# A hybrid decoder layer on eight cores: every weight subtraction on VectorE, none on GpSimd, and tables that place each split

## The chip, the cores and the metric

The kernel runs on the 8 NeuronCores of one Trainium2 chip. Each core computes 64 of the 512 positions, and nothing passes between cores. Each core has a matrix engine (TensorE, PE in the profile), a vector engine (VectorE, DVE), an activation engine (ScalarE, ACT), a general engine (GpSimd, POOL) and a queue that starts the DMA transfers here (SyncE, SP). Every engine runs its own program in order and waits on semaphores of the others. The metric is the device time of the slowest core in microseconds (us).

## What is computed

One layer of a decoder trunk for a 512 x 1024 input in float32, cut here to its products and what lies between them:

```python
h = rms_norm(x, norm_mix_g)
q_a, k_a, v_a, q_m, k_m, v_m, o_m, i_m, f_m, g_a, g_m = split(h @ w_in)
y_attn = merge_heads(moba_attention(rope(q_a), rope(k_a), v_a)) @ w_branch_attn        # 8 heads of 64
q_m, k_m = split(silu(causal_dwconv([q_m, k_m])))                                     # width 4
hm = rms_norm(mlstm(q_m, k_m, v_m, i_m + i_bias, f_m + f_bias))                       # 4 heads of 128
y_mlstm = (hm * sigmoid(o_m)) @ w_branch_mlstm
x = x + (sigmoid(g_a) * y_attn + sigmoid(g_m) * y_mlstm) @ w_out
u = causal_dwconv(rms_norm(x, norm_ffn_g) @ w_up)                                     # width 3, 2 x 2816 columns
gate, up = split(u)
x = x + (silu(gate) * up) @ w_down
out = rms_norm(x, norm_final_g)
```

## The kernel before

The weights come as 63 tiles of 128 x 2048 float32 (1 MB each), numbered 0 to 62 in the order in which they are used: `VM`, `KM`, `QM`, `O`, `KA`, `VA`, `QA` (tiles 0 to 13, projections for keys, values and queries), `GM` and `GA` (gates), `BM` and `BA` (branches, 14 to 25), `OUT` (26 to 29), `UP` (30 to 51: 11 units `u` of two tiles each) and `DN` (52 to 62). A tile lands in one of a dozen slots `w_slot`, and a slot is loaded again when the matrix engine has used the tile in it.

To keep float32 accuracy the matrix engine multiplies in three passes with split operands. ScalarE copies each tile to a short form (`split_hi`: `w_hi` from `w_slot`, six buffers), and then a subtraction makes the rest (`lo_half`: `w_lo` = `w_slot` - `w_hi`, written over the slot). The matrix engine waits for both. In the kernel before, the list `BY_POOL` gives 30 of these subtractions to GpSimd and the other 32 whole tiles to VectorE (tile 0 is split in quarters by its own code).

The list `ORDER` sets the order of work on all engines: 32 steps `kv` (keys and values, four steps to a tile), the smaller items between them, the eight attention heads (`score`, `probT`, `pv`) with the gate tiles beside them, then `BA`, `BM`, `mrgT`, `OUT`, `x2T`, the up-projection `UP` with the transposes `uT` that feed the gated unit, and `DN`. Each engine's program goes through `ORDER` and does its share of an item in `consume`. Where a split stands in the programs of ScalarE and VectorE is worked out by rules: `with_upper` holds the upper halves four or six tiles ahead of their use, `with_lower` puts VectorE's subtraction behind them, at most one for an item, and none ahead of the items in `URGENT_ACT` and `URGENT_DVE`. The accumulation banks are dealt in turn by `plan_banks`.

Four places matter below. At step `kv 8` VectorE works out the gate rows of the recurrence in four parts (`gate_rows`, a long chain of small instructions on four partitions), and ScalarE takes their logarithm between parts 1 and 2. `expm` is a small transpose of those rows for which the bank of the output gate `O` has to be emptied by ScalarE. At `UP 0 0` VectorE and ScalarE work out the inverse root of the second normalisation (`rstd2`), by which each unit's result is scaled (`u_sb`) ahead of its transpose. In `uT` ScalarE writes the first tap of the convolution and VectorE adds eight more, and one and two units later come the product with the gate (`ps<-ps,cv`) and the rest of the result (`act_hl`).

## Time and profile before

| | |
|---|---|
| time, median of 3 runs (range) | 335.86 us (335.27 to 337.59) |
| the profiled execution's own time | 335.07 us |
| its span, from the first to the last instruction, slowest core (core 1) | 332.7 us |
| spans of the eight cores | 329.1 to 332.7 us |
| busy, core 1: PE, DVE, ACT, POOL | 285.5, 229.3, 198.2, 177.5 us |
| weight subtractions on POOL | 30, 168.6 us in all |
| weight subtractions on DVE (128 x 2048) | 32, 99.3 us in all |
| upper halves on ACT (128 x 2048) | 62, 116.6 us in all |
| moved by DMA | 72.40 MB, mean 218 GB/s |

The times below are of core 1, counted from the start of its span. Busy times are of one execution. A line `L529` is the subtraction, whichever engine runs it, since one helper writes it.

### The profile page before, as it was taken

To read this page: it belongs to the slowest core of one execution; us is meant where nothing else is said; L and a number is where in the kernel's file an instruction comes from. 1 tells how busy PE (TensorE), PEld (TensorE's weight loads), DVE (VectorE), ACT (ScalarE), POOL (GpSimd) and SP (SyncE) were. 2 spreads that over 40 slices of the span, in tenths; PEclk is the share of its full clock that TensorE was granted. 3 is DMA by queue.
4 is the path that set the end of the run, shared out by engine and by line. 5 is a ranking of instruction groups with operands and counts; after the bars stand their busy time and mean duration, and the time that the engine had idled before them with its cause. 6 is when DMAs were issued, how large, how long until landed. Compare 5 with 4: busy or idle time off the path is not lost.

```text
span 332.3 us, 4615 instructions; the slowest of 8 cores (329.1 to 332.7 us)
## 1 busy us (share of the span) xinstructions
PE 285.5 (86%) x1337; PEld 197.7 (59%) x1337; DVE 229.3 (69%) x369; ACT 198.2 (60%) x277; POOL 177.5 (53%) x49
## 2 busy tenths in 40 slices
PE   4969999296699989999999999894999899849870
PEld 4846877184488778786555756552565555538550
DVE  0667596658827572376543527777999999999984
ACT  3462977412493782155767557666987776748523
POOL 1000040005194519050654538793999999999923
PEclk9998999699879999999999999999899999969977
DMA  7999730863601130794999979999799999960001
GB/s 189 245 345 302 282 126 2 234 271 129 250 2 56 70 126 3 246 348 150 329 302 342 382 206 267 340 337 355 267 345 313 322 335 346 291 227 0 0 0 32
DMA packets 11446, 72.40 MB, mean 218 GB/s; under 512 B 1557, under 2 KB 1685, under 8 KB 3231
## 3 DMA queue, kind: packets, MB, share of 16 engines
q1 hardware_dynamic: 10991, 72.01, 65.4%
q10 hardware_dynamic: 432, 0.11, 0.3%
q8 instruction: 11, 0.18, 0.2%
q14 instruction: 12, 0.10, 0.1%
HBM read 71.59 MB, written 0.26 MB: 216 GB/s over the span
## 4 chain that ended last, share of the span: by engine, by line
PE 41%; issue 24%; DVE 13%; POOL 8%; ACT 7%; DMA 4%; SPq 1%; POOLq 1%; DVEq 0%; ACTq 0%
POOL w_lo L529 8%; PE ps L1293 7%; PE ps L1294 7%; PE ps L1295 7%; PE ps L1323 4%; PE ps L1328 4%; PE ps L1324 4%; DMA x_win<-xT 4%; DVE w_lo L529 3%; ACT w_hi L634 3%; PE ps L1547 2%; DVE cacc L1044 2%; DVE nrm L1212 1%; ACT ps L716 1%; PE ps L1457 1%
## 5 line engine op out<-in xcount | busy, mean ns | idle before, releaser
L529 POOL TENSOR_TENSOR w_lo<-w_slot,w_hi 128x2048 fp32r<-128x2048 f32 x30 | 168.6, 5647 | 102.4 <-ACT w_hi L634 102.4
L634 ACT ACTIVATE w_hi<-w_slot 128x2048 fp32r<-128x2048 f32 x62 | 116.6, 1919 | 15.4 <-PE ps L1295 6.5
L529 DVE TENSOR_TENSOR w_lo<-w_slot,w_hi 128x2048 fp32r<-128x2048 f32 x32 | 99.3, 3110 | 7.6 <-ACT w_hi L634 5.7
L1323 PE MATMUL ps<-w_hi,h_hi 128*66 128x512 f32 x136 | 54.8, 403 | 7.1 <-POOL w_lo L529 4.0
L1324 PE MATMUL ps<-w_lo,h_hi 128*66 128x512 f32 x136 | 54.3, 400 | 0.0
L1328 PE MATMUL ps<-w_hi,h_lo 128*66 128x512 f32 x136 | 37.3, 396 | 0.0
L1293 PE MATMUL ps<-hT_hi,w_hi 128*128 128x512 f32 x64 | 27.2, 425 | 6.2 <-DVE w_lo L529 6.1
L1323 PEld LDWEIGHTS ps<-w_hi,h_hi 128*66 128x66 f32 x136 | 18.8, 138 | 19.8 <-issue 9.0
L1294 PE MATMUL ps<-hT_lo,w_hi 128*128 128x512 f32 x64 | 26.6, 416 | 0.0
L1295 PE MATMUL ps<-hT_hi,w_lo 128*128 128x512 f32 x64 | 26.5, 413 | 0.0
L1328 PEld LDWEIGHTS ps<-w_hi,h_lo 128*66 128x66 f32 x136 | 18.6, 138 | 12.8 <-issue 0.6
L1324 PEld LDWEIGHTS ps<-w_lo,h_hi 128*66 128x66 f32 x136 | 18.9, 139 | 11.6 <-issue 0.6
L1293 PE MATMUL ps<-w_hi,hT_hi 128*128 128x512 f32 x48 | 19.4, 403 | 0.9 <-DVEq L1006 0.9
L1234 DVE SCALAR_TENSOR_TENSOR cv<-ps,par,cv 128x64 f32<-128x64 f32 x88 | 18.8, 274 | 1.1
L1294 PE MATMUL ps<-w_lo,hT_hi 128*128 128x512 f32 x48 | 18.8, 392 | 0.0
L1293 PEld LDWEIGHTS ps<-hT_hi,w_hi 128*128 128x128 f32 x64 | 13.0, 203 | 9.7 <-issue 6.7
L1295 PE MATMUL ps<-w_hi,hT_lo 128*128 128x512 f32 x48 | 18.7, 390 | 0.0
L1547 PE MATMUL ps<-w_hi,act_hl 128*128 128x512 f32 x44 | 14.0, 442 | 5.3 <-DVEq L1250 5.3
L816 ACT ACTIVATE cv<-ps,par 128x64 f32<-128x64 f32 x44 | 10.2, 317 | 13.9 <-DVE ps L1242 13.9
L1547 PE MATMUL ps<-w_lo,act_hl 128*128 128x512 f32 x44 | 14.0, 442 | 3.0 <-POOL w_lo L529 3.0
L596 POOL CAST mask_b<-mask_f 66x512 bf16<-66x512 f32 x1 | 0.6, 607 | 28.9 <-DMA mask_f<-key_mask 28.9
L1295 PEld LDWEIGHTS ps<-hT_hi,w_lo 128*128 128x128 f32 x64 | 13.0, 202 | 3.1
(269 smaller groups left out, 443.9 us busy)
## 6 DMA issues: line engine op xcount, KB each, us to landing
w_slot<-w SPq DMA_DIRECT2D x62, 1024.0 KB, 9.2
xt<-x_tok SPq DMA_DIRECT2D x1, 2048.0 KB, 20.1
x_win<-xT SPq DMA_DIRECT2D x4, 256.0 KB, 5.6
w_slot<-w SPq DMA_DIRECT2D x4, 256.0 KB, 5.8
x_win<-xT SPq DMA_DIRECT2D x1, 1024.0 KB, 12.8
wif<-w_if SPq DMA_DIRECT2D x1, 272.0 KB, 12.4
x_own<-x_own SPq DMA_DIRECT2D x1, 264.0 KB
x<-x_own SPq DMA_DIRECT2D x1, 264.0 KB
```

The source lines that it names most:

```text
L529: eng.tensor_tensor(lo(n), raw(n), hi(n).bitcast(F32), ALU.subtract).then_inc(done, 1)
L634: act.activation(hi(n), raw(n), ACT.Copy).then_inc(hi_ready, 1)
L816: ins = act.activation(cv[:, u % 2, t, :], T(tag, 4, NQ)[:, t, HALO:], ACT.Copy, scale=par[:, c:c + 1])
L1044: ins = dve.scalar_tensor_tensor(a[:, sh:], B(tag)[:, 0:WIN - sh], tap_m(TAPS_M - 1 - sh, MH + m), a[:, sh:], ALU.mult, ALU.add)
L1234: ins = dve.scalar_tensor_tensor(cv[:, u % 2, t, :], T(tag, 4, NQ)[:, t, HALO - sh:NQ - sh], par[:, c:c + 1], cv[:, u % 2, t, :], ALU.mult ...
L1293: pe.matmul(dst, l_hi, r_hi, start=start, stop=False)
L1294: pe.matmul(dst, l_hi, r_lo, start=False, stop=False)
L1295: return pe.matmul(dst, l_lo, r_hi, start=False, stop=stop)
L1323: pe.matmul(dst, hi(k), wh[:, k, :], start=first and k == 0, stop=False)
L1324: pe.matmul(dst, hi(k), wl[:, k, :], start=False, stop=False)
L1328: ins = pe.matmul(dst, lo(k), wh[:, k, :], start=False, stop=last and k == KC - 1)
L1547: ins = pe.matmul(B(("DN", n)), act_hl[:, f, :, :].rearrange("p a c -> p (a c)"), wv[part][:, 2 * j + n, :], start=(f == 0 and part == 0), ...
```

## The change

No subtraction is left on GpSimd: `BY_POOL` is empty. The rules that placed the splits are gone, and two tables take their place, one number for each of the tiles 4 to 62: `UPPER_AT` for ScalarE and `LOWER_AT` for VectorE. Both programs call `here()` ahead of each item and at some points inside items (between the parts of the gate rows, in the second `num`, in `UP 0 0`, ahead of the gated unit's later steps), and the call writes the splits whose number is the count of calls so far. The transposes `uT` stand two units behind `UP` instead of one. The banks of the late items are fixed by role: `UP` alternates between two, `uT` goes round four. The scaling of `u_sb` moves from VectorE to ScalarE, with three buffers instead of two, and `rstd2` is worked out in fewer steps. A start of VectorE's list of 59 numbers stands for the tables here:

```diff
-          ("OUT", 0, 1), ("x2T", 0), ("OUT", 1, 1), ("x2T", 1), ("UP", 0, 0), ("UP", 1, 0), ("UP", 0, 1), ("UP", 1, 1),
-          ("uT", 0)]
+          ("OUT", 0, 1), ("x2T", 0), ("OUT", 1, 1), ("x2T", 1), ("UP", 0, 0), ("UP", 1, 0), ("UP", 0, 1), ("UP", 1, 1)]
 for _u in range(2, NU):
-    ORDER += [("UP", _u, 0), ("UP", _u, 1), ("uT", _u - 1)]
-ORDER += [("DN", 0), ("uT", NU - 1)] + [("DN", _c) for _c in range(1, NU)]
+    ORDER += [("UP", _u, 0), ("UP", _u, 1), ("uT", _u - 2)]
+ORDER += [("DN", 0), ("uT", NU - 2), ("DN", 1), ("uT", NU - 1)] + [("DN", _c) for _c in range(2, NU)]
...
-BY_POOL = [n for n, load in enumerate(LOADS) if 7 < n < len(LOADS) - 2 and (
-    n < LOAD_AT[("GM", 0, 0)] or load == ("UP", 1, 0) or n % 2 == 0 and load != ("UP", 0, 0))]
+BY_POOL = []
...
+LOWER_AT = [13, 14, 17, 21, 21, 26, 26, 43, 43, 43, 45, 47, 53, 56, 57, 57, 67, 71, 75, 75, 80, 83, 88, 89, 91,
...
+def tiles_at(place, at):
+
+    return [n for n in range(LEAD, len(LOADS)) if at[n - LEAD] == place]
...
+        elif name == "UP":
+            if item[2] == 0:
+                use(item[:2], item[1] % 2)
+        elif name == "uT":
+            use(item, 2 + item[1] % 4)
...
                 if item == ("UP", 0, 0):
                     act.wait_ge(ss2_ready, 1)
-                    act.activation(nrm[0:NQ, 1, 0:1], nrm[0:NQ, 0, 2:3], ACT.Sqrt, scale=1.0 / D,
-                                   bias=eps[0:NQ, :]).then_inc(root_ready, 1)
+                    act.activation(nrm[0:NQ, 1, 0:1], nrm[0:NQ, 0, 1:2], ACT.Sqrt, scale=1.0 / D,
+                                   bias=nrm[0:NQ, 0, 2:3]).then_inc(root_ready, 1)
                     act.activation(dummy[:, 0:1], eps[:, :], ACT.Silu)
+                if name == "UP" and item[2]:
+                    u = item[1]
+                    wait_full(act, tag)
+                    if u == 0:
+                        act.wait_ge(rstd2_ready, 1)
+                    if u >= 3:
+                        wait_full(act, ("uT", u - 3))
+                    act.activation(u_sb[u % 3][:, :], B(tag)[0:NQ, :], ACT.Copy, scale=rstd2).then_inc(freesem(tag), 1)
...
+            places = itertools.count(1)
+
+            def here():
+
+                for n in tiles_at(next(places), LOWER_AT):
+                    if n in BY_VECTOR:
+                        split_lo(n)
...
                         for part in range(4):
+                            if part:
+                                here()
                             gate_rows(part)
...
-                    dve.wait_ge(x2_sq, 2)
-                    dve.tensor_tensor(nrm[0:NQ, 0, 2:3], nrm[0:NQ, 0, 0:1], nrm[0:NQ, 0, 1:2], ALU.add).then_inc(ss2_ready, 1)
+                    sums, mean, minus_half = nrm[0:NQ, 0, 0:2], nrm[0:NQ, 0, 2:3], nrm[0:NQ, 0, 3:4]
+                    here()
+                    dve.wait_ge(x2_sq, 1)
+                    link(dve.tensor_scalar(mean, sums[:, 0:1], 1.0 / D, EPS, ALU.mult, ALU.add))
+                    link(dve.tensor_scalar(minus_half, sums[:, 0:1], -0.5 / D, -0.5 * EPS, ALU.mult, ALU.add))
                     dve.wait_ge(x2_sq, 2)
...
-                    dve.tensor_scalar(u_sb[:, u % 2, :], B(tag)[0:NQ, :], rstd2, None, ALU.mult).then_inc(freesem(tag), 1)
...
-            for item, splits in with_lower():
-                if item[0] != "DN":
-                    consume(item)
-                for n in splits:
-                    split_lo(n)
-                if item[0] == "DN":
-                    consume(item)
+            for item in ORDER:
+                here()
+                consume(item)
+            here()
```

What this moves is seen in VectorE's program. The first place is the gate rows at `kv 8`. Before, they run through without a split (their last ten instructions; L971 is the end of part 2, L975 the start of part 3), and tile 5 follows them; the subtractions of tiles 3 and 4 stand ahead of the first part, which these rows no longer show:

```order
L969 TENSOR_TENSOR rows<-rows,valid_s 4x512
L971 SCALAR_TENSOR_TENSOR rows<-ones_r,rows 4x128 x4
L975 TENSOR_TENSOR rows<-rows 4x512
L976 COPY carry<-rows 4x1
L978 TENSOR_TENSOR carry<-carry,rows 4x1 x2
L981 TENSOR_SCALAR rows<-rows,carry 4x128 x3
L983 SCALAR_TENSOR_TENSOR rows<-ones_r,carry,rows 4x512
L985 TENSOR_SCALAR nm<-rows 4x66
L986 TENSOR_TENSOR nm<-nm,rows 4x66
L529 TENSOR_TENSOR w_lo_153<-w_slot_141,w_hi_46 128x2048
```

In the changed kernel, from the end of part 1 (L969) to the start of part 3 (L979); the subtraction is line L512 there:

```order
L968 TENSOR_TENSOR rows<-rows,valid_s 4x512
L969 TENSOR_TENSOR rows<-rows,pen 4x512
L512 TENSOR_TENSOR w_lo_159<-w_slot_147,w_hi_50 128x2048
L972 SCALAR_TENSOR_TENSOR rows<-rows 4x512
L973 TENSOR_TENSOR rows<-rows,valid_s 4x512
L975 SCALAR_TENSOR_TENSOR rows<-ones_r,rows 4x128 x4
L512 TENSOR_TENSOR w_lo_155<-w_slot_143,w_hi_46 128x2048
L979 TENSOR_TENSOR rows<-rows 4x512
```

Tile 4 has moved into the gap between parts 1 and 2, tile 5 from behind part 3 to ahead of it, and only tile 3 is left ahead of the chain.

The second place is the start of the up-projection on VectorE, from the second half of the residual (`x`) to the inverse root. Before:

```order
L1194 SCALAR_TENSOR_TENSOR x_78<-ps,x_78 66x512
L1197 NO_OP
L1201 TENSOR_TENSOR ps<-ps,par 128x264
L1205 TENSOR_TENSOR h_lo<-ps,h_hi 128x264
L1208 NO_OP
L529 TENSOR_TENSOR w_lo_161<-w_slot_149,w_hi_47 128x2048
L1212 TENSOR_TENSOR nrm<-nrm 66x1
L868 TENSOR_SCALAR nrm<-nrm 66x1
```

In the changed kernel:

```order
L1200 SCALAR_TENSOR_TENSOR x_80<-ps,x_80 66x512
L1203 NO_OP
L512 TENSOR_TENSOR w_lo_161<-w_slot_149,w_hi_51 128x2048
L512 TENSOR_TENSOR w_lo_163<-w_slot_151,w_hi_47 128x2048
L1207 TENSOR_TENSOR ps<-ps,par 128x264
L1211 TENSOR_TENSOR h_lo<-ps,h_hi 128x264
L1214 NO_OP
L512 TENSOR_TENSOR w_lo_157<-w_slot_145,w_hi_48 128x2048
L1220 TENSOR_SCALAR nrm<-nrm 66x1
```

Tiles 32 and 33 now stand ahead of the work on `x2T 1`, and tile 34 ahead of the inverse root, where one subtraction (tile 33) stood before; tiles 35 to 39 follow the inverse root in a row.

The third place is a unit of the up-projection in its steady course on VectorE. Before:

```order
L1234 SCALAR_TENSOR_TENSOR cv<-ps,par,cv 128x64 x8
L1242 TENSOR_TENSOR ps<-ps,cv 128x128
L1247 TENSOR_TENSOR act_hl<-ps,act_hl 128x2x64
L1250 NO_OP
L1222 TENSOR_SCALAR u_sb<-ps,nrm 66x512
L529 TENSOR_TENSOR w_lo_159<-w_slot_147,w_hi_46 128x2048
```

In the changed kernel (units of one and of two subtractions take turns about the gated unit's steps):

```order
L1241 SCALAR_TENSOR_TENSOR cv<-ps,par,cv 128x64 x8
L1250 TENSOR_TENSOR ps<-ps,cv 128x128
L1256 TENSOR_TENSOR act_hl<-ps,act_hl 128x2x64
L1259 NO_OP
L512 TENSOR_TENSOR w_lo_164<-w_slot_152,w_hi_49 128x2048
L512 TENSOR_TENSOR w_lo_165<-w_slot_153,w_hi_50 128x2048
```

The scaling of `u_sb` is gone from VectorE, and the subtraction that GpSimd did for the unit has come in its place.

## Rows read from the trace of the kernel before

**Rows 1.** Windows: engines' busy time and instructions, clock, DMA share, GB/s

```profile
core 1: us, PE busy (x) PEld busy (x) DVE busy (x) ACT busy (x) POOL busy (x), PEclk, DMA share, GB/s
160.00:180.00 20.00, 20.00 (x112) 11.35 (x113) 8.26 (x8) 14.73 (x20) 11.65 (x3) 1.00 1.00 317
260.00:280.00 20.00, 18.05 (x86) 10.82 (x85) 18.67 (x37) 14.75 (x25) 20.00 (x4) 1.00 1.00 337
```

**Rows 2.** The page's chain that ended last, shares of the span by line

```profile
POOL w_lo L529 8%; PE ps L1293 7%; PE ps L1294 7%; PE ps L1295 7%; PE ps L1323 4%; PE ps L1328 4%; PE ps L1324 4%; DMA x_win<-xT 4%; DVE w_lo L529 3%; ACT w_hi L634 3%; PE ps L1547 2%; DVE cacc L1044 2%; DVE nrm L1212 1%; ACT ps L716 1%; PE ps L1457 1%
```

**Rows 3.** That chain in order of time: start us, us, what

```profile
271.38 0.71 POOL w_lo L529
...
278.00 0.75 POOL w_lo L529
...
317.83 6.45 PE ps L1547 x20
```

**Rows 4.** The subtraction's line: count, duration ns min/median/max, first and last start

```profile
L529 DVE TENSOR_TENSOR w_lo<-w_slot,w_hi x32: 2273/2586/5567, 23.5 to 319.8; 128x2048 fp32r<-128x2048 f32 x32
L529 POOL TENSOR_TENSOR w_lo<-w_slot,w_hi x30: 4591/5422/6727, 76.0 to 311.1; 128x2048 fp32r<-128x2048 f32 x30
```

**Rows 5.** Groups by line and shape, 240 to 290 us: busy, mean | idle before

```profile
L529 POOL TENSOR_TENSOR w_lo<-w_slot,w_hi 128x2048 fp32r<-128x2048 f32 x8 | 53.2, 6687 | 0.0
...
L816 ACT ACTIVATE cv<-ps,par 128x64 f32<-128x64 f32 x32 | 7.4, 316 | 11.8 <-DVE ps L1242 11.8
```

**Rows 6.** Timeline of DVE, one gated unit: start us, us, what, idle before

```profile
260.22 1.85 DVE L1234 SCALAR_TENSOR_TENSOR cv<-ps,par,cv 128x64 f32<-128x64 f32 x8
...
262.80 0.75 DVE L1222 TENSOR_SCALAR u_sb<-ps,nrm 66x512 f32<-66x512 f32 x1 [0.34 <-DVE act_hl L1247]
```

**Rows 7.** Timeline of DVE from the gate rows to the first key convolution

```profile
42.20 5.09 DVE L529 TENSOR_TENSOR w_lo<-w_slot,w_hi 128x2048 fp32r<-128x2048 f32 x2 [0.27 <-DVE trig L902]
...
54.02 0.68 DVE L968 SCALAR_TENSOR_TENSOR rows<-rows 4x512 f32<-4x512 f32 x1 [2.05 <-ACT rows L693]
...
61.17 2.27 DVE L529 TENSOR_TENSOR w_lo<-w_slot,w_hi 128x2048 fp32r<-128x2048 f32 x1
69.16 0.70 DVE L1039 TENSOR_TENSOR ps<-ps,rstdF 128x512 f32<-128x512 f32 x1 [5.71 <-PE ps L1295]
...
73.21 2.28 DVE L529 TENSOR_TENSOR w_lo<-w_slot,w_hi 128x2048 fp32r<-128x2048 f32 x1
```

**Rows 8.** Timeline of PE: second tile of QM, and first matmuls behind three waits

```profile
49.03 0.40 PE L1323 MATMUL ps<-w_hi,hT_hi 128*69 128x512 f32 x1
63.59 0.77 PE L1293 MATMUL ps<-hT_hi,w_hi 128*128 128x512 f32 x1 [6.09 <-DVE w_lo L529]
83.19 0.66 PE L1323 MATMUL ps<-w_hi,h_hi 128*66 128x512 f32 x1 [2.90 <-DVE w_lo L529]
90.38 0.18 PE L1475 MATMUL ps<-ident,nm 4*66 4x4 f32 x1 [1.54 <-ACT osig L769]
```

**Rows 9.** Window behind the longest of these waits, columns as in Rows 1

```profile
64.00:68.00 4.00, 4.00 (x11) 3.03 (x10) 0.00 (x0) 1.16 (x1) 0.00 (x0) 0.50 1.02 299
```

**Rows 10.** Timeline of POOL at the start of the up-projection

```profile
210.01 17.84 POOL L529 TENSOR_TENSOR w_lo<-w_slot,w_hi 128x2048 fp32r<-128x2048 f32 x3 [2.20 <-ACT w_hi L634]
```

**Rows 11.** Timeline of DVE at the start of the up-projection

```profile
215.41 0.69 DVE L1194 SCALAR_TENSOR_TENSOR x<-ps,x 66x512 f32<-66x512 f32 x1 [0.39 <-PE ps L1328]
...
223.31 4.55 DVE L1212 TENSOR_TENSOR nrm<-nrm 66x1 f32<-66x1 f32 x1
...
231.42 2.28 DVE L529 TENSOR_TENSOR w_lo<-w_slot,w_hi 128x2048 fp32r<-128x2048 f32 x1
233.62 0.74 DVE L1222 TENSOR_SCALAR u_sb<-ps,nrm 66x512 f32<-66x512 f32 x1
```

**Rows 12.** Timeline there: the inverse root's table load (ACT) and the first transposes (PE)

```profile
227.95 1.28 ACT L805 ACT_TABLE_LOAD   x1 [6.49 <-DVE nrm L1212]
...
231.75 0.67 PE L1335 MATMUL ps<-ident,u_sb 66*128 66x66 f32 x4 [4.65 <-DVE u_sb L1222]
```

**Rows 13.** Timeline of DVE: its last two subtractions

```profile
314.51 7.54 DVE L529 TENSOR_TENSOR w_lo<-w_slot,w_hi 128x2048 fp32r<-128x2048 f32 x2 [0.27 <-DVE act_hl L1247]
```

More of the change, by code:

```diff
@@ L15 @@
+import itertools
 from contextlib import ExitStack
@@ L157 @@
 FIRST_HALF, VALUES = LOAD_AT[(KV[-1], 0, 0)], LOAD_AT[(KV[-1], 0, 1)]
[L162 to L163 removed]
+BY_POOL = []
 BY_VECTOR = [n for n in range(len(LOADS)) if n not in BY_POOL]
[L166 to L201 removed]
+UPPER_AT = [11, 12, 16, 16, 17, 18, 22, 36, 36, 36, 39, 41, 48, 50, 51, 51, 53, 54, 63, 64, 68, 72, 84, 85, 85,
+            87, 91, 91, 92, 92, 93, 96, 97, 100, 100, 102, 104, 104, 106, 106, 111, 114, 114, 119, 122, 124,
+            124, 128, 128, 128, 130, 133, 138, 138, 148, 151, 151, 152, 156]
+LOWER_AT = [13, 14, 17, 21, 21, 26, 26, 43, 43, 43, 45, 47, 53, 56, 57, 57, 67, 71, 75, 75, 80, 83, 88, 89, 91,
+            94, 95, 96, 100, 100, 102, 103, 103, 106, 106, 106, 109, 111, 111, 113, 120, 120, 125, 130, 130,
+            132, 133, 135, 139, 142, 142, 147, 152, 152, 156, 159, 160, 164, 164]
+def tiles_at(place, at):
+    return [n for n in range(LEAD, len(LOADS)) if at[n - LEAD] == place]
+MLSTM_DONE, ANGLES_DONE = -1, -2
 def lo_count(n):
@@ L314, in build @@
         act_hl = place("act_hl", [P, NF, 2, OWN], F32R, at_a)
-        u_sb = place("u_sb", [NQ, 2, BW], F32, at_a + NF * 2 * OWN * 4)
+        at_u = at_a + NF * 2 * OWN * 4
         at_m = region(max(SLOT + NT * MH * (MD + 1) * 4, SLOT + 8 * TR))
@@ L335, in build @@
         at_p = region(4 * WIN * 4)
+        u_sb = [place(f"u_sb{i}", [NQ, BW], F32, a) for i, a in enumerate((at_u, at_u + BW * 4, at_r + D * 4))]
         prob = place("prob", [NQ, 4, WIN], F32, at_p)
@@ L634, in split_hi @@
                 act.activation(hi(n), raw(n), ACT.Copy).then_inc(hi_ready, 1)
+            places = itertools.count(1)
+            def here():
+                for n in tiles_at(next(places), UPPER_AT):
+                    split_hi(n)
             act.wait_ge(par_loaded, 16)
@@ L847, in consume @@
                     act.activation(out_sb[:, BW:], x3g[:, BW:], ACT.Copy, scale=nrm[0:OWN, 5, 1:2]).then_inc(out_ready, 1)
-            for item, splits in with_upper():
-                if item[0] != "DN":
-                    consume(item)
-                for n in splits:
-                    split_hi(n)
-                if item[0] == "DN":
-                    consume(item)
+            for item in ORDER:
+                here()
+                consume(item)
+            here()
         @block.vector
@@ L864, in split_lo, with here @@
                 lo_half(dve, n, lo_ready)
+            places = itertools.count(1)
+            def here():
+                for n in tiles_at(next(places), LOWER_AT):
+                    if n in BY_VECTOR:
+                        split_lo(n)
             def newton(v, y, t, sums, r, n):
@@ L1034, in consume @@
                         for part in range(4):
+                            if part:
+                                here()
                             gate_rows(part)
@@ L1142, in consume @@
                     if e:
+                        here()
                         v, y, t = nrm[0:NQ, 2, :], nrm[0:NQ, 3, :], nrm[0:NQ, 6, :]
@@ L1239, in consume @@
                 if 0 <= late - 1 < NU:
+                    here()
                     v = late - 1
@@ L1244, in consume @@
                 if 0 <= late - 2 < NU:
+                    here()
                     v = late - 2
@@ L1279, in consume @@
                     dve.tensor_scalar(out_sb[:, 0:BW], x3g[:, 0:BW], y, None, ALU.mult).then_inc(out_ready, 1)
-            for item, splits in with_lower():
-                if item[0] != "DN":
-                    consume(item)
-                for n in splits:
-                    split_lo(n)
-                if item[0] == "DN":
-                    consume(item)
+            for item in ORDER:
+                here()
+                consume(item)
+            here()
         @block.tensor
@@ L1529, in _ @@
                     wait_freed(pe, ("UP", item[1]))
-                    transposes(tag, u_sb[:, item[1] % 2, :], NQ)
+                    transposes(tag, u_sb[item[1] % 3], NQ)
                 if name == "DN":
```

44 lines of the change are left out of this document (10 added, 34 removed).

## The prediction

> **What bounds the kernel now.** I read the windows first. In the attention stage PE is busy for all 20 of 20 us while DVE works 8.26 and POOL 11.65; in the up-projection POOL is busy for all 20, DVE for 18.67, PE for 18.05, and the DMA share is 1.00 in both [rows 1]. So no single engine bounds the kernel, and a change of the subtractions is worth what the stages before and after the attention give. The page's chain puts GpSimd's subtraction first of all lines, with 8% [rows 2], and in order of time it shows where: in the up-projection each unit ends in a wait for POOL, 6.62 us apart (271.38 to 278.00) [rows 3]. The groups agree: 8 subtractions of 6687 ns on POOL, with no idle time before them [rows 5]. That is not POOL's own speed: its fastest took 4591 ns, and DVE's took 2273 ns at best but 2586 in the median [rows 4]. The two slow each other down. With POOL idle, DVE took 2.28 us for one and was free for the next instruction after 2.20 (231.42 to 233.62) [rows 11]. So a pair of tiles costs 6.62 us on two engines and would cost 4.40 on DVE alone.
>
> Two other places stand on the path. Ahead of the keys' second tile PE waits 6.09 us for a subtraction of DVE, which starts at 61.17 because the whole chain of gate rows is ahead of it [rows 7, 8]. And at the start of the up-projection a DVE instruction on 66 x 1 elements takes 4.55 us and ends, at 227.86, where three subtractions of POOL end, at 227.85 [rows 10, 11]; behind it PE waits 4.65 us [rows 12].
>
> That last pair of rows shows DVE held until GpSimd is done. The Trainium skill (SBUF — State Buffer, "Who interferes with whom") has the rule: a VectorE instruction with two SBUF inputs and a GpSimd instruction that reads SBUF exclude each other, and the later one waits for the other's end. The trace agrees here; by that rule a pair of subtractions would cost the sum of both alone, 4.59 + 2.27 = 6.86 us [rows 4], and the measured 6.62 is what my sum goes by.
>
> **Early: gate rows to the recurrence.** Times are those of the trace before. Before, tiles 3 and 4 (42.20 to 47.29) stand ahead of the gate chain [rows 7]. Afterwards only tile 3 does, so the chain starts 2.6 us sooner, at 44.7. Tile 4 falls behind part 1, into the 2.05 us for which DVE waited for ACT's logarithm [rows 7], and is done at about 51.8 instead of 47.3. PE wants it at 49.03 [rows 8]: a new wait of 2.8 us, nearly as long as the one of 2.90 behind which a matmul took 0.66 us instead of 0.40 [rows 8]; I add 1.6 us for eight matmuls at 0.43 instead of 0.23 us apart. Tile 5 is done at about 57, before part 3. PE reached its use at 57.5 (63.59 less 6.09) and now reaches it at 57.5 + 2.8 + 1.6 = 61.9, without a wait. So the 6.09 us become 4.4, but behind them the clock was 0.50, the lower of the two levels (1.2 of 2.4 GHz) [rows 9], and the first step of 12 matmuls took 5.6 us, to 69.16 [rows 7], instead of 2.8. Now it ends at 64.7, 4.4 us sooner.
>
> From there the path is DVE's: two convolutions of 4.05 us (69.16 to 73.21 [rows 7]), about 1.0 for the key's last step (an estimate: one more instruction of 0.70 and its end), two subtractions of 2.2 (tiles 7 and 8; 8 was POOL's), a third convolution: 64.7 + 4.05 + 4.05 + 1.0 + 4.5 + 4.05 = 82.4. ACT's tanh and, queued behind it, the output gate add some 1.5 (an estimate: two instructions of that size), and PE gets to `expm` at 83.9, where it was 90.38 [rows 8]. **Gain 6.5 us.** The bounds: 8.1 if PE keeps the higher clock in the new wait and nothing else is late; 3.0 if a split of ACT or DVE stands 3.5 us longer in this chain, about what one subtraction and the clock behind a wait cost.
>
> **Middle: keys to the residual, 90 to 215.** PE is full [rows 1], so nothing is gained, the shift is only handed on. What hides the tiles that come over from POOL is DVE's idle time: 8.26 us of 20 are used, and three or four subtractions in 20 us add 7 to 9. Followed through the new order with these durations, tiles 11 to 13 (moved behind three products of the recurrence) are ready 1 to 6 us ahead of PE, and the tightest step (`mrgT 0`) has 0.3 us to spare; both are estimates. Cover gone costs 2.3 us for each tile that is late. I take 0. The transfers follow PE's use of the slots, so they shift with it; they are at share 1.00 [rows 1], and I count no gain from them. The L1212 kind of block is gone from DVE here too, off the path.
>
> **Late: from the second half of the residual to the end.** Here DVE becomes the bound, and I add up all its work from 216.4 (215.41 + 0.69 + 0.27 to the next) [rows 11]:
> - tiles 32 to 62, 31 subtractions by 2.20 [rows 11]: 68.2 us;
> - the second `x2T`, two instructions under 0.7 and a wait for ACT between them, by estimate 1.7 us;
> - the inverse root: the 4.55 us block is gone, what stays is ACT's table load of 1.28 [rows 12], and its root and six small instructions, by estimate 2.0: 3.3 us;
> - 11 gated units, each 2.58 us from its first tap to where `u_sb` began (260.22 to 262.80, with the 0.34 us wait) [rows 6]; `u_sb` itself, 0.75, has gone to ACT, which was idle for 11.8 us in 50, or 1.6 in a unit [rows 5]: 28.6 us.
>
> That ends at 216.4 + 68.2 + 1.7 + 3.3 + 28.6 = 318.2, where the last subtraction ended at 322.05 [rows 13]. PE's last matmuls end 2.2 us behind it as before (324.28 [rows 3]). **Gain 3.9 us.** The transposes' lag of two, the third buffer and the fixed banks take away PE's wait for `u_sb` before it goes on; since DVE is later than PE by then, I price them at nothing. Note what the sum says: a steady unit costs DVE 2 x 2.20 + 2.58 = 6.98 us, more than the 6.62 of before; the gain comes from the root (4.6) and from the last eleven tiles (2.2 to 2.6 each, where pairs cost 6.62). PE was busy 18.05 of 20 us [rows 1], 6.0 in a unit of 6.62, and ACT 14.75, 4.9 in a unit and 5.6 with the scaling, so neither is later. Bounds: 8 if the waits inside the units (0.34 each) and the one for the root vanish; -4 if each unit waits 0.7 us more for ACT, which now has the scaling in its queue ahead of the taps.
>
> **A rule against it.** GpSimd's 20 of 20 busy us beside DVE's 18.67 [rows 1] were work that DVE now takes on top of its own, and it fills up. The Trainium skill (Perfetto Trace Analysis, "Optimizing Scalar/DVE Operations") says that where VectorE is saturated some of its work may be worth giving to ScalarE or even GpSimd, and in the same place that the port shared with GpSimd may make that useless. By its first half the up-projection should lose: 11 units x (6.98 - 6.62) = 4 us, which is in my sum; by its second half the tail gains, as above.
>
> **Sum.** 6.5 + 3.9 = 10.4 us off the profiled execution's 335.07 is 324.7; the median of the runs is 0.8 higher, so I predict **325.5 us**.
>
> **Rivals.**
> 1. The queue eats the early gain. All of DVE's splits are now in one program, each ahead of something. A subtraction whose upper half or tile is late holds the score maxima or the gated unit behind it, and PE waits 2.3 us and then runs 1.6 behind. Two such places (7.8 us) leave 333.3, within 1%. For it: 0.3 us of slack at `mrgT 0`, and ACT's splits wait for buffers that PE has to free. Against: in 160 to 180 DVE is idle 11.7 us of 20 [rows 1]. The Trainium skill (TensorE: Matmul & The Clock Gate, "Architectural detail: the array is 16× 32×32, not 1× 128×128") says it of the queues: ScalarE and VectorE run strictly in order.
> 2. Slower: DVE's subtraction stays dear. If its 2586 ns in the median [rows 4] come from the DMA's writes or ACT's reads and not from GpSimd, the late sum grows by 31 x (s - 2.20): with s = 2.59 the time is 337.6; the early gain is gone from s = 2.54, and 1% is lost from 2.65. With the mean of 3.10 (99.3 us by 32) it is 353. Against it: the one at 231.42 took 2.28 while the DMA was at full share.
> 3. More than forecast: PE keeps its clock in the new wait (1.6 us more) and the units overlap better (4 more): 320.
> 4. The change doesn't do what it says: POOL's program would still hold subtractions. Its new order holds none, so I give this nothing.
>
> **Chances.** About 1% (3.4 us) is what a measurement of this kernel can tell from no change. Forecast, 321 to 330: 0.56. Rival 3, below 321: 0.14. Rival 1, half in the faster part (330 to 332.5) and half within 1%: 0.24. Rival 2: 0.06. Faster by over 1%: 0.56 + 0.14 + 0.12 = 0.82; within 1%: 0.12; slower: 0.06. The range leaves out 0.06 below and 0.14 above: 317.5 to 333.
>
> **What would show it.** Right: POOL's subtractions gone and all of DVE's (128 x 2048) at 2.27 to 2.30 us; a new PE wait of 2 to 3 us at the second tile of `QM`, none ahead of the key's second tile; `expm` at 84 and the first `score` 6 to 7 us earlier; PE without waits to the residual; no small DVE instruction over 0.5 us at the inverse root; units 7.0 us apart, and PE waiting for DVE's subtraction in the last third. Wrong: a wait of PE for DVE between 90 and 215, subtractions above 2.4 us, or units over 7.3 us apart, which says that ACT's queue has become the bound.

## The result, and the profile after

The changed kernel takes **324.45 us** in the median (323.46 to 326.04, 4 runs), the kernel before 335.58 us beside it (335.27 to 337.59); the ratio is **0.966, 95% interval 0.961 to 0.972**. The forecast was 325.5 us in 317.5 to 333. Executions in which one die took over 1% longer at a lower granted clock, or that took over 1.5% more than the kernel's fastest, are left out of every median here and below. The profiled execution took 323.46 us; its slowest core is core 7 (span 321.9 us), but rows are compared below on core 1 (320.8 us), the core of the rows before.

Three views of core 1 first: all subtractions of line `L512` (before: [rows 4]), two stretches (columns as in [rows 1]), and PE's waits.

```profile
engine op xcount: duration ns min/median/max, first and last start us, forms
L512 DVE TENSOR_TENSOR w_lo<-w_slot,w_hi x62: 2273/2285/2295, 23.3 to 308.2; 128x2048 fp32r<-128x2048 f32 x62
```

```profile
160.00:180.00 20.00, 20.00 (x118) 11.51 (x117) 12.68 (x10) 14.76 (x25) 0.00 (x0) 1.00 0.99 329
260.00:280.00 20.00, 16.92 (x80) 10.29 (x80) 19.15 (x36) 19.12 (x34) 0.00 (x0) 1.00 1.00 346
```

```profile
engine line waited for: us in total, times, longest us
PE ps L1341 <- DVEq L1259: 6.3, 2, 5.4
PE ps L1329 <- DVE w_lo L512: 5.2, 4, 3.2
PE ps L1553 <- DVE w_lo L512: 3.7, 3, 2.6
PE ps L1481 <- ACT osig L759: 3.3, 1, 3.3
```

All 62 subtractions are VectorE's, and the slowest took 2295 ns, beside a DMA share of 1.00: the 2586 ns in the median of before was GpSimd's doing, not the DMA's. In the attention stage DVE went from 8.26 to 12.68 us of 20 and PE stayed full. In the up-projection DVE is busy for 19.15 of 20, and it is what PE waits for (`L1259` is VectorE's report that a `uT` bank is free). ScalarE is nearly as full in these 20 us, 19.12 where it was 14.75: it now scales `u_sb`, and eight upper halves fall into them instead of seven. From 216 to 311 us VectorE is busy for 87.6 of 95 us and ScalarE for 73.7.

Where the time went, by milestones of core 1 (first matmul of each):

| | before | after | sooner by |
|---|---|---|---|
| `expm` | 90.38 | 84.20 | 6.2 |
| first `mscore` | 120.59 | 114.08 | 6.5 |
| first `x2T` | 213.01 | 205.84 | 7.2 |
| last subtraction ends | 322.05 | 310.46 | 11.6 |
| last matmul ends | 324.27 | 312.23 | 12.0 |

So on core 1 6.5 us come from the early stage, 0.7 in the middle, 4.4 from the late stage and 0.4 behind it. Core 1 is not every core: in the median of the eight, the first `mscore` comes 5.5 us sooner (119.65 to 114.12) and the last matmul 11.1 us (323.31 to 312.25). Behind `mscore` all cores agree, with 5.3 to 5.6 us.

The early wait is where the forecast put it. PE on core 1, at the second tile of `QM`:

```profile
51.82 0.47 PE L1329 MATMUL ps<-w_hi,hT_hi 128*69 128x512 f32 x1 [3.16 <-DVE w_lo L512]
52.09 0.63 PE L1330 MATMUL ps<-w_lo,hT_hi 128*69 128x512 f32 x1
52.52 0.63 PE L1329 MATMUL ps<-w_hi,hT_hi 128*69 128x512 f32 x1
```

The same place on core 7, and the granted clock (the third column from the right) behind the wait, of core 1 and then of core 7:

```profile
54.74 0.42 PE L1329 MATMUL ps<-w_hi,hT_hi 128*69 128x512 f32 x1 [3.30 <-DVE w_lo L512]
55.00 0.40 PE L1330 MATMUL ps<-w_lo,hT_hi 128*69 128x512 f32 x1
55.23 0.40 PE L1329 MATMUL ps<-w_hi,hT_hi 128*69 128x512 f32 x1
```

```profile
52.00:54.00 2.00, 2.00 (x6) 0.51 0.00 0
```

```profile
55.00:57.00 2.00, 2.00 (x10) 1.00 0.00 0
```

Behind 3.16 us without work the matmuls follow at 0.43 us and the clock is 0.51, the lower of the two levels (1.2 of 2.4 GHz); behind 3.30 us they follow at 0.23 with the full clock. On the eight cores this wait lasts 2.1 to 3.3 us. The matmuls behind it follow at 0.43 us from the second on for cores 0, 1 and 3 (waits of 2.32, 3.16 and 3.27 us) and at first at 0.23 for the other five (2.10 to 3.30 us). So the length of this wait alone does not tell whether the clock falls.

In the late stage there is no blocked small instruction any more, where [rows 11] had one of 4.55 us. DVE on core 1, the inverse root and then one unit (before: [rows 6]):

```profile
217.54 0.14 DVE L1220 TENSOR_SCALAR nrm<-nrm 66x1 f32<-66x1 f32 x1
217.79 0.15 DVE L1221 TENSOR_SCALAR nrm<-nrm 66x1 f32<-66x1 f32 x1
218.11 0.21 DVE L1224 TENSOR_SCALAR nrm<-nrm 66x1 f32<-66x1 f32 x1 [0.18 <-DVE nrm L1221]
220.09 0.16 DVE L1227 RECIPROCAL nrm<-nrm 66x1 f32<-66x1 f32 x1 [1.77 <-ACT nrm L795]
...
262.82 1.81 DVE L1241 SCALAR_TENSOR_TENSOR cv<-ps,par,cv 128x64 f32<-128x64 f32 x8
264.55 0.29 DVE L1250 TENSOR_TENSOR ps<-ps,cv 128x128 f32<-128x128 f32 x1
264.75 2.28 DVE L512 TENSOR_TENSOR w_lo<-w_slot,w_hi 128x2048 fp32r<-128x2048 f32 x1
266.94 0.28 DVE L1256 TENSOR_TENSOR act_hl<-ps,act_hl 128x128 fp32r<-128x128 f32 x1
267.50 4.50 DVE L512 TENSOR_TENSOR w_lo<-w_slot,w_hi 128x2048 fp32r<-128x2048 f32 x2 [0.27 <-DVE act_hl L1256]
```

From 209 us on VectorE waits for ScalarE at the root (1.8 us) and once for 0.6 us in the second `x2T`; nearly everything else is work, or the short gap (0.27 us here, 0.69 at most) that follows its own last instruction of a unit.

### The profile page after: what moved, and what is told of

Its sections match the earlier page's. It is cut to its first block, busy times and chain, and to the rows that moved or that the text cites. A ratio compares the mean times of both kernels' runs of the same rounds, so it can differ in the third digit from the quotient of the medians.

```text
span 321.9 us, 4615 instructions; the slowest of 8 cores (319.3 to 321.9 us)
## 1 busy us (share of the span) xinstructions
PE 282.9 (88%) x1337; PEld 195.4 (61%) x1337; DVE 254.6 (79%) x388; ACT 205.4 (64%) x288; POOL 8.6 (3%) x19
## 4 chain that ended last, share of the span: by engine, by line
PE 34%; DVE 29%; issue 19%; DMA 7%; ACT 6%; SPq 3%; DVEq 1%; POOLq 1%; ACTq 0%; POOL 0%
DVE w_lo L512 13%; DMA x_own<-x_own 7%; DVE cv L1241 5%; PE ps L1299 5%; PE ps L1334 5%; PE ps L1300 5%; PE ps L1329 5%; PE ps L1301 4%; PE ps L1330 4%; DVE cacc L1050 2%; ACT ps L706 1%; ACT xt L647 1%; SPq L533 1%; PE ps L1341 1%; PE ps L1463 1%
## 5 line engine op out<-in xcount | busy, mean ns | idle before, releaser
L512 DVE TENSOR_TENSOR w_lo<-w_slot,w_hi 128x2048 fp32r<-128x2048 f32 x62 | 139.9, 2285 | 5.4 <-DVE act_hl L1256 2.1
L1330 PE MATMUL ps<-w_lo,h_hi 128*66 128x512 f32 x136 | 53.5, 393 | 0.0
L1299 PE MATMUL ps<-hT_hi,w_hi 128*128 128x512 f32 x64 | 26.4, 412 | 1.1 <-ACT vm L670 1.0
L1330 PEld LDWEIGHTS ps<-w_lo,h_hi 128*66 128x66 f32 x136 | 18.6, 137 | 11.1
L916 DVE SCALAR_TENSOR_TENSOR hT_lo<-x_win,par,hT_hi 128x512 fp32r<-128x512 f32 x8 | 5.7, 750 | 11.4 <-ACT hT_hi L632 11.3
L1300 PEld LDWEIGHTS ps<-hT_lo,w_hi 128*128 128x128 f32 x64 | 12.6, 197 | 2.8
L1553 PEld LDWEIGHTS ps<-w_lo,act_hl 128*128 128x128 f32 x44 | 8.8, 211 | 7.9 <-issue 6.2
```

The lines of the kernel that those rows point to most:

```text
L512: eng.tensor_tensor(lo(n), raw(n), hi(n).bitcast(F32), ALU.subtract).then_inc(done, 1)
L916: dve.scalar_tensor_tensor(hT_lo[:, k, :], x_win[:, k, :], par[:, PAR_G1 + k:PAR_G1 + k + 1], hT_hi[:, k, :].bitcast(F32), ALU.mult, ALU.s ...
L1299: pe.matmul(dst, l_hi, r_hi, start=start, stop=False)
L1300: pe.matmul(dst, l_hi, r_lo, start=False, stop=False)
L1330: pe.matmul(dst, hi(k), wl[:, k, :], start=False, stop=False)
L1553: ins = pe.matmul(B(("DN", n)), act_hl[:, f, :, :].rearrange("p a c -> p (a c)"), wv[part][:, 2 * j + n, :], start=(f == 0 and part == 0), ...
```

## The experiments

My theory going in: the early gain is one of places in the tables, and the late gain is VectorE's own sum (31 subtractions at 2.20, 11 units at 2.58), which GpSimd no longer disturbs. The rivals: the engine does not matter and the tables, buffers and lag did it; or the engine alone did it.

Twelve kernels ran. The start differs between cores and chips by some us (in usb_dve the eight cores reach `expm` between 78.3 and 90.8 us). So the table also gives a stretch that leaves the start out: from the first matmul of `mscore` to the end of PE's last, in the profile, on the core named. In the changed kernel it is 198.1 or 198.2 us on all eight cores. The edited kernels vary more: 206.1 to 208.4 in late_pool, 214.9 to 217.7 in rules_dve, 207.1 to 208.6 in usb_dve, 202.0 to 203.5 in lag_one. The stretch tells the late edits; the early ones are in the ratio.

| run | median us | kernel before beside it | ratio, 95% interval | stretch us (core) |
|---|---|---|---|---|
| kernel before | 335.58 | | 1 | 203.7 (1) |
| the change | 324.45 | 335.58 | 0.966, 0.961 to 0.972 | 198.1 (1), 198.1 (7) |
| late_pool | 334.98 | 336.66 | 0.994, 0.990 to 0.998 | 208.4 (3) |
| mid_pool | 328.07 | 336.66 | 0.973, 0.966 to 0.980 | 200.0 (5) |
| early_old | 329.35 | 336.66 | 0.977, 0.969 to 0.984 | 198.1 (1) |
| rules_dve | 358.65 | 336.66 | 1.064, 1.056 to 1.073 | 217.5 (4) |
| usb_dve | 334.70 | 336.88 | 0.994, 0.988 to 0.999 | 208.3 (1) |
| lag_one | 331.09 | 336.88 | 0.986, 0.976 to 0.995 | 203.5 (0) |
| pool_reads | 339.77 (one run) | 336.88 | none | 212.6 (2) |
| pool_writes | 326.83 (two runs) | 336.88 | 0.970, 0.960 to 0.979 | 198.1 (2) |
| after_again | 324.77 (two runs) | 338.03 | 0.961, 0.956 to 0.966 | 198.1 (0) |
| no_drain | 321.89 | 338.03 | 0.953, 0.948 to 0.958 | 193.6 (0) |
| early_new | 322.45 | 338.03 | 0.954, 0.950 to 0.958 | 198.1 (0) |
| both | 317.89 | 338.03 | 0.942, 0.938 to 0.947 | 193.7 (0) |

### late_pool: half of the late tiles back on GpSimd

```diff
-BY_POOL = []
+BY_POOL = list(range(32, 61, 2))
```

> The changed kernel, but the even tiles from 32 to 60 (15 of the 31 late ones) are subtracted by GpSimd again; tables, banks, lag and the scaling on ScalarE stay. My theory: the late gain is VectorE's own sum (31 x 2.20 us), and two engines that subtract hold each other up. GpSimd then needs 15 x 6.69 = 100 us from about 207, as before the change, so its last tile comes at 310 to 314 instead of 308 and VectorE's subtractions take 2.5 us or more in the median: 328 to 331 us, 4 to 6 more than the changed kernel's 324.45. Rival: the tables, the third buffer and the lag make the gain, and the engine does not matter: 323 to 326, with VectorE much less busy.

Slower than expected: the stretch grows by 10.3 us (8.0 on the core where it grows least), and the whole by the ratio of the two ratios, 0.994 / 0.966, some 2.9%. Four instructions on core 3 show how; the first two rows are GpSimd's (the second row holds two subtractions run together, the first of them the row above), the third is VectorE's.

```profile
204.02 5.49 POOL L512 TENSOR_TENSOR w_lo<-w_slot,w_hi 128x2048 fp32r<-128x2048 f32 x1 [159.91 <-ACT w_hi L617]
204.02 12.04 POOL L512 TENSOR_TENSOR w_lo<-w_slot,w_hi 128x2048 fp32r<-128x2048 f32 x2 [159.91 <-ACT w_hi L617]
...
205.31 6.36 DVE L512 TENSOR_TENSOR w_lo<-w_slot,w_hi 128x2048 fp32r<-128x2048 f32 x1
```

GpSimd's first ends at 204.02 + 5.49 = 209.51. VectorE's begins at 205.31 and ends at 211.67, 2.2 us behind that, about what it takes alone. GpSimd's second ends at 204.02 + 12.04 = 216.06, which is 211.67 plus 4.4. Each stands until the other has nearly finished, so a pair costs almost the sum: 6.55 us from one end of GpSimd's to the next, where 4.59 and 2.20 alone make 6.79. VectorE's 17 subtractions from 204 us on took 4.4 us in the median. PE then waits 4.4 us for VectorE's `x` at the first `x2T`, where it waited 0.4 in the changed kernel. The engine matters in this stage, by twice what I gave it: I had counted GpSimd's queue, and not that a VectorE which stands is late with its short steps too, as with this `x`.

### mid_pool: half of the middle tiles back on GpSimd

```diff
-BY_POOL = []
+BY_POOL = list(range(10, 30, 2))
```

> The changed kernel, but the even tiles from 10 to 28 (10 tiles, from the keys to the output projection) are subtracted by GpSimd again. My theory: PE is full there and VectorE half idle, so the engine changes nothing: 323.5 to 326 us, with no new wait of PE between 90 and 205. Rival: the engine matters everywhere, because a subtraction on GpSimd takes 4.6 to 6.7 us and holds VectorE's short steps: 327 or more, with PE waiting for a subtraction in that stretch.

Between the two: the median lies in the rival's range, but the kernel before was 1.1 us slower beside this run, and the ratio's interval overlaps the changed kernel's, so the times alone don't decide. The stretch does: it is 199.9 or 200.0 us on all eight cores, 1.9 more. Against the expectation PE has two new waits, both for a short step of VectorE and not for a subtraction. Core 5:

```profile
PE ps L1341 <- DVE ga L1187: 0.9, 1, 0.9
PE ps L1299 <- DVE qT_lo L1073: 0.5, 1, 0.5
```

"PE is full, so the engine changes nothing" is nearly true: what it misses is that a VectorE held by GpSimd is late with its own small steps, which is the half of the rival that held.

### early_old: tiles 4 and 5 at their old places

```diff
-LOWER_AT = [13, 14, 17, ...
+LOWER_AT = [11, 15, 17, ...
```

> The changed kernel with two numbers of the table put back: tile 4 is subtracted ahead of the gate chain and tile 5 behind it, as before the change. My theory: the 3.2 us wait of PE at the second tile of QM goes, but at the second tile of the keys a wait of 5 to 6 us comes back with the half clock behind it; the first mLSTM key step ends some 4 us later (69 instead of 64.8), expm starts at 88 to 90 instead of 84.2, and nothing later makes it up: 328 to 331 us. Rival: between 160 and 280 the DMA's share is 1.00, so the later stages run at the pace of the transfers and swallow an early shift: 324 to 326.

Nearly as expected. PE's wait at the keys' second tile is back (core 1, the latest of the eight):

```profile
PE ps L1299 <- DVE w_lo L512: 6.2, 1, 6.2
```

`expm` starts at 91.97 there and between 86.0 and 89.3 on the other cores; the median of the eight is 88.3, where the changed kernel has 84.4. The stretch behind is 198.1 us as in the changed kernel (200.4 on cores 4 and 5, at a mean granted clock of 0.91 and 0.92), and the median is 329.35. The rival, that a stage at full DMA share swallows an early shift, falls: nothing is made up. The intervals of the two ratios still touch (0.969 and 0.972), so it is the rows that part the two kernels. Two numbers of a table carry some 4 us of the early gain, 1.1% by the ratios; the rest of it, 1 to 2 us, lies in places that were not put back.

### rules_dve: the engine alone

```diff
-BY_POOL = [n for n, load in enumerate(LOADS) if 7 < n < ...
+BY_POOL = []
...
-        splits = [] if before_urgent(at, URGENT_DVE) else ready[:1]
+        splits = [] if before_urgent(at, URGENT_DVE) else ready[:2]
```

The edit is to the kernel before.

> The kernel before, with VectorE subtracting every tile and GpSimd none, and nothing else of the change: the old rules place the splits (VectorE may take two at a time instead of one), the scaling of u_sb stays on VectorE, the transposes lag one unit. My theory: the early gain is one of places, so it is absent; in the late part VectorE's sum has 11 x 0.67 = 7.4 us of scaling on top of my 101.8, which takes the late gain away: 333 to 342 us, no better than the 335.58 of before. Rival: the engine alone makes the late gain: 329 to 332.

Both theories miss: it is 6.4% slower than before, 17 us beyond my upper end. The steady unit is as my sum has it. DVE on core 4, from one first tap to the next:

```profile
283.69 1.81 DVE L1233 SCALAR_TENSOR_TENSOR cv<-ps,par,cv 128x64 f32<-128x64 f32 x8
285.42 0.29 DVE L1241 TENSOR_TENSOR ps<-ps,cv 128x128 f32<-128x128 f32 x1
285.62 0.28 DVE L1246 TENSOR_TENSOR act_hl<-ps,act_hl 128x128 fp32r<-128x128 f32 x1
286.24 0.75 DVE L1221 TENSOR_SCALAR u_sb<-ps,nrm 66x512 f32<-66x512 f32 x1 [0.34 <-DVE act_hl L1246]
286.90 4.48 DVE L528 TENSOR_TENSOR w_lo<-w_slot,w_hi 128x2048 fp32r<-128x2048 f32 x2
291.31 0.85 DVE L1233 SCALAR_TENSOR_TENSOR cv<-ps,par,cv 128x64 f32<-128x64 f32 x4
```

291.31 less 283.69 is 7.62 us, my 6.98 plus 0.67 of scaling; a unit took 6.62 before. Ten units make 10 of the 13.8 us by which the stretch is longer (217.5 against 203.7). Another 6.8 us go between `expm` and the first `mscore` (37.0 us, before 30.2). On all eight cores it takes 35.9 to 37.0 us now and took 29.2 to 30.3. There VectorE now has four subtractions among the steps of the recurrence and of the keys, where before GpSimd had three and VectorE none, and PE waits 2.1 us at `cosT` for a step of ScalarE and 3.1 at a key step for a bank that VectorE frees. That the subtractions cause these two waits is read from their order, and was not tried apart. The choice of engine, alone, loses.

### usb_dve: the scaling back on VectorE

```diff
-                    act.activation(u_sb[u % 3][:, :], B(tag)[0:NQ, :], ACT.Copy, scale=rstd2).then_inc(freesem(tag), 1)
+                    dve.tensor_scalar(u_sb[u % 3][:, :], B(tag)[0:NQ, :], rstd2, None, ALU.mult).then_inc(freesem(tag), 1)
```

The waits around the line move with it.

> The changed kernel with one step moved back: the scaling of u_sb (66 x 512, once in each of 11 units) is done by VectorE instead of ScalarE; three buffers, banks, lag and tables stay. My theory: VectorE is the bound from 209 us to the end, so its sum grows by 11 x 0.67 = 7.4 us and the time with it: 330 to 333 us. Rival: the first six units are 5.8 us apart in PE's rows, so VectorE has room there and only the last five scalings count: 326 to 328.

The theory holds and is 3 us short: the stretch grows by 10.2 us (9.0 to 10.5 over the cores), and the median lies above my 330 to 333. VectorE on core 1, the group of the scaling:

```profile
L1229 DVE TENSOR_SCALAR u_sb<-ps,nrm 66x512 f32<-66x512 f32 x11 | 8.1, 744 | 3.3 <-PE ps L1334 1.9 <-DVE act_hl L1256 1.4
```

Besides its own time it brings 3.3 us of waits into VectorE's program. That VectorE has room in the first six units falls.

### lag_one: transposes one unit behind

```diff
-    ORDER += [("UP", _u, 0), ("UP", _u, 1), ("uT", _u - 2)]
+    ORDER += [("UP", _u, 0), ("UP", _u, 1), ("uT", _u - 1)]
```

The first and the last lines of that part of the list follow.

> The changed kernel with the transposes one unit behind the up-projection instead of two, everything else as it is (the third buffer is then not needed). My theory: VectorE's sum stays the same, and PE, which is earlier than VectorE, only loses time that it would wait anyway: 323.5 to 326.5 us, though PE then waits for u_sb in every unit. Rival: the lag is what keeps PE at work; a wait of about 1 us in each of 11 units makes it 328 or more.

My theory falls: the stretch is 203.5 us, 5.4 longer, as long as before the change. But the rival's wait, for `u_sb` in each unit, is not what the rows show. PE's waits on core 0, and then VectorE's, both from 200 us on:

```profile
PE ps L1342 <- DVEq L1260: 9.8, 4, 3.5
...
PE ps L1342 <- ACT u_sb L806: 1.5, 1, 1.5
```

```profile
DVE ps L1251 <- ACT ps L824: 3.4, 2, 1.9
DVE cv L1242 <- ACT cv L815: 2.6, 3, 1.2
```

PE stands 9.8 us at transposes whose bank VectorE has not yet freed, and VectorE stands 6.0 us for ScalarE's gate and first tap. In the changed kernel VectorE has none of these 6.0 us. Late transposes do not explain them: by the profile ScalarE waits for no transpose between 200 and 312 us. Most of these 6.0 us go to work that stands behind upper halves in ScalarE's program. Core 0, at the longest of these waits:

```profile
240.77 0.93 ACT L815 ACTIVATE cv<-ps,par 128x64 f32<-128x64 f32 x4 [4.56 <-DVE ps L1251]
241.57 3.73 ACT L618 ACTIVATE w_hi<-w_slot 128x2048 fp32r<-128x2048 f32 x2
245.18 0.29 ACT L824 ACTIVATE ps<-cv 128x128 f32<-128x128 f32 x1
...
245.57 0.30 DVE L1251 TENSOR_TENSOR ps<-ps,cv 128x128 f32<-128x128 f32 x1 [1.95 <-ACT ps L824]
```

Two upper halves (3.73 us) stand between a first tap and the gate that VectorE wants. This happens twice here, and both of VectorE's waits for the gate (3.4 us) are behind such a pair. ScalarE's upper halves also wait longer for PE, 7.6 us instead of 1.8. In the changed kernel the gate follows its first tap at once, but for one unit with a single upper half between. The places in the tables count calls, and a lag of one moves the calls against the tables, on both engines. So the 5.4 us are the price of the lag together with the displaced splits. What the lag alone costs, with tables fitted to it, was not tried.

### pool_reads and pool_writes: the contention by itself

```diff
-            for n in BY_POOL:
-                lo_half(pool, n, lo_ready_pool)
+            for n in range(22):
+                link(pool.tensor_tensor(spare, again, again, ALU.subtract))
```

For the second kernel the loop is 40 times `pool.memset(spare, 0.0)`. `spare` is the idle `probT`, `again` the identity, repeated.

> The changed kernel, and GpSimd is given work that nobody uses: from the second transposes of x2 on, 22 subtractions on 128 x 768 elements, both inputs from SBUF, one after the other. It prices the contention by itself. My theory: VectorE's instruction with two SBUF inputs and GpSimd's exclude each other, so some 22 x 1.7 us of GpSimd's work is added to VectorE's sum almost in full: single subtractions of VectorE take 3 us and more while it lasts, and the time is 340 us or more. Rival: they only share bandwidth, VectorE's subtractions grow from 2.28 to some 2.6 us: 326 to 332.

> As the run before, but GpSimd's unused work is 40 memsets of 128 x 768 elements, which write SBUF and read nothing. My theory: what excludes VectorE is GpSimd's reading, so nothing happens: VectorE's subtractions stay at 2.28 us and the time at 323.5 to 326. Rival: any use of SBUF by GpSimd holds VectorE: subtractions above 2.5 us while it lasts, and 330 us or more.

Reads cost 14.5 us (stretch 212.6), writes nothing (198.1). Consecutive instructions of the first, on core 2, GpSimd, VectorE, GpSimd:

```profile
224.88 1.47 POOL L594 TENSOR_TENSOR probT<-ident 128x768 f32<-128x768 f32 x1
...
225.05 3.44 DVE L512 TENSOR_TENSOR w_lo<-w_slot,w_hi 128x2048 fp32r<-128x2048 f32 x1
...
226.49 3.33 POOL L594 TENSOR_TENSOR probT<-ident 128x768 f32<-128x768 f32 x1
```

Undisturbed, GpSimd's takes 1.47 us and VectorE's 2.28. VectorE's, begun at 225.05, ends 2.14 us after GpSimd's end at 226.35; GpSimd's next ends at 229.82, 1.3 after that. They take turns. The whole is 339.77 us, just under my 340. GpSimd's 22 take 22 x 1.47 = 32 us alone, but only 13 subtractions of VectorE run beside them, each 1.1 us longer (3.37 in the mean); the taps are not held (274 ns each, 277 in the changed kernel). So 14.5 us of the 32 reach the stretch, not "almost in full". The kernel with the memsets took 326.83 us, 0.8 above my range, but its stretch is 198.1 us on all eight cores. Beside the 40 memsets the subtractions stay at 2284 ns in the median:

```profile
225.84 8.88 DVE L512 TENSOR_TENSOR w_lo<-w_slot,w_hi 128x2048 fp32r<-128x2048 f32 x4
...
226.10 8.48 POOL L594 MEMSET probT<- 128x768 f32 x10
```

Four subtractions in 8.88 us, 2.2 each, with ten memsets beside them. The Trainium skill (SBUF — State Buffer, "Who interferes with whom") says just this, that a GpSimd instruction which only writes SBUF does not contend with a VectorE instruction that has two SBUF inputs; the trace agrees.

### after_again, no_drain, early_new, both: what the theory is good for

If VectorE's sum is the bound, a wait inside it is worth its length, and the early wait at `QM` could be had too.

```diff
-                    dve.wait_ge(act_ready, v + 1)
-                    dve.nop().then_inc(freesem(("uT", v)), 1)
...
-                wait_bank(pe, tag)
+                if tag[0] == "uT" and tag[1] >= 4:
+                    pe.wait_ge(act_ready, tag[1] - 3)
+                else:
+                    wait_bank(pe, tag)
```

That is `no_drain`; `early_new` is three numbers for VectorE and two for ScalarE:

```diff
-UPPER_AT = [11, 12, 16, ...
+UPPER_AT = [10, 11, 16, ...
-LOWER_AT = [13, 14, 17, 21, 21, ...
+LOWER_AT = [11, 13, 17, 21, 22, ...
```

> The changed kernel once more, unaltered, so that the next three are compared with it on the same chip. Expected: 324 to 329 us, and 228.0 us from the first matmul of expm to PE's last matmul, as on both cores that were read of its first profile (227.9 to 228.0).

> The changed kernel with one kind of wait taken off VectorE: behind each unit's last subtraction (L1256) VectorE waited for that instruction's own end to report the PSUM bank free; now PE waits for the end itself, and VectorE goes on. In the changed kernel the gaps behind these 11 instructions add up to 3.44 us. My theory: VectorE's sum is the bound from 209 us on, so the time falls by about those 3.4 us: 224.3 to 225.5 us from expm to the last matmul instead of 228.0. Rival: since the lag of one unit showed that PE and VectorE also hold each other by the banks, the sum alone is not the bound and the gain is under 1 us.

> The changed kernel with other places for the early splits alone: VectorE takes tile 4 ahead of the gate chain, tile 5 where it waits for the logarithm (both upper halves a place sooner on ScalarE), and tile 8 behind the third key convolution instead of ahead of it. My theory: PE's wait of 3.2 us at QM goes and none comes at the keys' second tile; then VectorE's chain of convolutions sets the time of expm, which comes 2 to 3.5 us sooner, and the gain is handed on: 1.5 to 3.5 us off the whole. Rival: the chain starts later by a whole subtraction, the convolutions with it, and nothing is gained or 1 us is lost.

> The changed kernel with the two edits of the two runs before together. If both theories hold, the gains add, since one lies ahead of expm and one behind 209 us: 5 to 7 us off the changed kernel, a ratio to the kernel before of 0.946 to 0.952. If both rivals hold: no difference from the changed kernel.

The changed kernel repeats (stretch 198.1 us; from `expm` 228.4, not 228.0, as the clock between `expm` and `mscore` varies). `no_drain` takes 4.5 us off the stretch on core 0, more than the 3.44 of the gaps: the next instruction also starts sooner, 0.08 us ahead of the end of the one before it, which is 0.9 us for 11. The same rows as in the changed kernel, without the 0.27 us:

```profile
264.65 0.28 DVE L1256 TENSOR_TENSOR act_hl<-ps,act_hl 128x128 fp32r<-128x128 f32 x1
264.85 4.48 DVE L512 TENSOR_TENSOR w_lo<-w_slot,w_hi 128x2048 fp32r<-128x2048 f32 x2
```

Six cores have this stretch of 193.6 or 193.7 us; cores 2 and 3, at a mean granted clock of 0.92 and 0.93, have 197.4 and 197.5.

`early_new` has no wait at `QM`; its waits for subtractions on core 0 are now later:

```profile
PE ps L1329 <- DVE w_lo L512: 5.2, 3, 4.1
...
PE ps L1299 <- DVE w_lo L512: 1.7, 1, 1.7
```

4.1 us of them stand at the second tile of `O`, 1.7 behind `expm` at tile 8. In the median of the cores `expm` comes 3.4 us sooner than in after_again and the first `mscore` 2.4, so the wait behind `expm` takes some of it back; by the medians of the runs 2.3 us are won. Theory and range hold. Both together reach **317.89 us, ratio 0.942 (0.938 to 0.947)**, 2.1% under the changed kernel by the medians of the same chip, and faster than both kernels. That is a little below my 0.946. The gains add, as the two stages are apart: the runs' medians give 2.9 and 2.3 us alone and 6.9 together, from two to four runs each, and PE's last matmul, in the median of the cores, comes 2.9 and 2.4 us sooner alone and 5.8 together.

## Why the prediction held, and where it did not

**What bounds the kernel.** Right. Subtractions of the two engines exclude each other (late_pool, pool_reads), and a pair costs 6.6 to 6.7 us because of that.

**The number.** Closer than its parts. In the median of the cores the early stage gave 5.5 us and not 6.5, and what lies behind it 5.5 and not 3.9. The two misses have opposite signs, and that the total came to 11.1 (forecast 10.4) is in part luck.

**Early, 6.5 us.** Right on core 1, with small misses that cancel. The new wait is 3.16 us and not 2.8; the clock behind it fell as I took it (0.43 us a matmul); the first key step ends and VectorE's convolution begins at 64.78, forecast 64.7; `expm` comes at 84.20, forecast 83.9. That core 7 kept its clock shows that the 1.6 us for it are a cost with a chance. early_old confirms the cause for some 4 us, two places in the table.

**Middle, 0.** Handed on as forecast, 6.5 at `mscore` and 7.2 at `x2T`; no wait of PE for a subtraction from 90 to 205 (its waits for VectorE there are 0.9 us for a bank in the keys, as before, and 0.4 at 205.84 for `x`). But I took the cover as a property of the stage, VectorE's idle time. rules_dve shows that it is a property of the places: with the same work put in by rules, 6.8 us are lost between `expm` and the first `mscore`.

**Late, 3.9 us.** The sum came out: I had 101.8 us from the second half of the residual to the last subtraction, and core 1 took 101.3 (209.19 to 310.46), of it 68.4 for 31 subtractions, 1.7 for `x2T`, 3.3 for the root, and 27.8 for 11 units (2.53 each, forecast 2.58; 11 x 2.58 is 28.4, where the sum has 28.6). The gain was 4.4, and 0.4 more behind it.

**The step that failed** is, as far as is known, the sentence behind that sum: "The transposes' lag of two, the third buffer and the fixed banks take away PE's wait for `u_sb` before it goes on; since DVE is later than PE by then, I price them at nothing." Taking back the lag cost 5.4 us, with the splits that it displaced. The sum takes VectorE as never standing, and in lag_one it stands 6.0 us for ScalarE, for the most part at gates and first taps behind upper halves in ScalarE's program. So what the sum left out is the order of ScalarE's work, which shifts when the lag moves the calls against the tables. How the 5.4 us divide stays open. That PE's lead in itself is worth anything is not shown. The third buffer, the fixed banks and the fewer steps at the root were not taken back one by one.

The scaling was mis-sized too: 0.75 in each unit as I had it (8.2 us), 10.2 measured, since on VectorE it brings waits of its own.

**Units 7.0 us apart** was wrong. The transposes of the first six units follow at 5.8 us, PE's own pace, and then at 5.1 to 7.7, 6.1 in the mean. VectorE's first taps are 6.4 us apart in the mean, in gaps of 4.1 to 9.1. The total is what the sum says, but the tables put eight subtractions (tiles 32 to 39) ahead of the first unit and do not give each unit two. So PE runs early and then waits (5.4 us at 283.5). VectorE was full all the while, as usb_dve shows.

**The rivals.** The queue did not eat the early gain; the subtraction did not stay dear (2285 ns; at 2540 ns, by the sum, the whole gain of 10.4 us would have been gone, and not the early one only, as the prediction has it); the units did not overlap better than the sum.
